# Page loads of the sample attention: issued by ScalarE instead of GpSimd, with ScalarE copying one key chunk in four instead of one in two

## The chip, the cores and the metric

The kernel runs on one core of one Trainium2 chip. The metric is the device time of one execution in microseconds (us). Times are medians of several runs; the profile is of one execution. The engines are PE (TensorE), DVE (VectorE), ACT (ScalarE), POOL (GpSimd) and SP (SyncE, which here only issues DMAs). ACT and POOL can issue DMAs as well.

## The reference

One inference step of a two-layer decoder: a prompt of 512 tokens and eight sample sequences of one new token each, which carry 2048 past tokens in paged caches (pages of 128 tokens, 256 float32 numbers a token for two key groups). Layer 0 is an attention layer with several branches. For the samples three of them are computed in the stage that the change touches:

```
o_slc = gathered_attention(qa, t, gather_rows(c_slc_k, ...), gather_rows(c_slc_v, ...), s, tbl_a)   # selected blocks
o_win, _ = dense_attention(qa, t, k_w, v_w, s_w, tbl_a, WINDOW)                                      # last 512 tokens
o_b = gathered_attention(qb, t, k_b, v_b, s_b, tbl_b)                                                # indexer-selected rows
```

Each is a softmax over `q . k * scale + bias(t - s)` with a mask, times the values. The kernel reads all 16 pages of each sequence for the branches called `slc` and `dsa` and masks what is not selected; the `win` branch reads four blocks of 128 tokens. The rest (projections, compression of keys and values, prompt attention, the convolution layer, norms) stands in other stages and is not touched.

## The kernel before, in words

The program is a row of stages with a barrier of all engines between them. The stage of the change is `stage_attend_samples` (from L1194). It goes through three kinds in the order `slc`, `win`, `dsa`. For each kind it first takes all keys of the eight sequences, then the softmax, then all values.

**Fills.** Keys and values come in fills of eight pages (1 MB; eight DMAs of 128 KB for the paged kinds, two of 512 KB for `win`). The list `fills` (L1212) has 72 of them: 16 key fills and 16 value fills for `slc`, 4 and 4 for `win`, 16 and 16 for `dsa`. There are eight slots (`SLOTS`): four in the tile `w`, four in `at_slots`. `fill(eng, n)` (L1247) makes engine `eng` wait until fill `n - 8` has been used up (`turned` for keys, `vused` for values) and then issue the DMAs. For a paged kind `load_pages` (L779) first reads eight page numbers into registers (L782, a TENSOR_LOAD) and then issues eight DMAs (L787). Even fills are issued by SP, odd ones by POOL. POOL does nothing else in the stage but two memsets (L1300, L1301).

**Keys.** A chunk `q` is two pages. PE transposes it with four matmuls into a PSUM bank (L1353; banks 3 and 4 in turn, `ps[:, 3 + q % 2]`), and signals `turned`. A copy out of PSUM into `at_kt` follows: by ACT (L1424, through the helper `keep_keys`) where `by_act[q]` holds, otherwise by DVE (L1275). Before chunk `q`, PE waits until the copy of chunk `q - 2` is done (L1347 to L1350). `by_act` is true for even `q`, so one bank is emptied by ACT and one by DVE. A sequence has eight chunks (`win`: two). After the chunks of sequence `s` PE runs the eight logit matmuls of sequence `s - 1` (`add_logits`, L1362). So the order is turn(0), turn(1), add(0), turn(2), add(1) and so on.

**Softmax.** After the last `add_logits` a chain over DVE and PE finds the maximum, and ACT takes the exponentials (L1434); further copies and transposes lead to the weights `at_pts`.

**Values.** PE multiplies the weights with the value pages (L1414), sequence by sequence, and signals `vused` after each fill.

The ACT program walks through `fills` in order (L1426): at each key fill it copies the chunks that are its own, at the last key fill of a kind it also waits for the exponentials. The order of every engine's work is written out by hand.

Of the kernel before, what the change touches and what calls it, by code (L numbers as in the profile page):

```python
# [778 lines left out]
def load_pages(k, sp, cache, dst, arrived, s, first, count):  # L779


    _, pages = k.nc.values_load_multi_w_load_instructions(k.pages[0:1, bass.ds(s * PG + first, count)], engines=[sp.engine], min_val=0, max_val=NPOOL - 1,  # L782
                                                          skip_runtime_bounds_check_because="a page table holds numbers of pages of the pool only")
    for g, page in enumerate(pages):
        src = cache[0, bass.ds(page, 1)]
        src = src.rearrange("o p g d -> (o p) (g d)") if len(src.shape) == 4 else src.rearrange("o p d -> (o p) d")
        sp.dma_start(dst[:, g, :], src).then_inc(arrived, 16)  # L787
# [406 lines left out]
def stage_attend_samples(k):  # L1194
# [13 lines left out]
    SLOTS = 8  # L1208
# [3 lines left out]
    fills = [(kind, kv, f) for kind in KINDS for kv in range(2) for f in range(NS * INFO[kind][1] // 8)]  # L1212
    fill_of = {what: n for n, what in enumerate(fills)}
    shows, seen = [], [0] * SLOTS
    for n, (kind, _, _) in enumerate(fills):
        seen[n % SLOTS] += 16 * (2 if kind == "win" else 8)
        shows.append(seen[n % SLOTS])


    chunk0, run0, total, runs_all = {}, {}, 0, 0  # L1220
    for kind in KINDS:
        chunk0[kind], run0[kind] = total, runs_all
        total += NS * INFO[kind][1] // 2
        runs_all += NS * (1 if kind == "win" else 2)
    by_act = [q % 2 == 0 for q in range(total)]
    acts = [sum(by_act[:q + 1]) for q in range(total)]
    dves = [q + 1 - acts[q] for q in range(total)]
    pts_done = {kind: sum(INFO[x][1] // 4 for x in KINDS[:i + 1]) for i, kind in enumerate(KINDS)}
    with ExitStack() as ctx:
# [13 lines left out]
        def slot(n):  # L1243
            b = n % SLOTS
            return (k.w[:, b, :] if b < 4 else more[:, b - 4, :]).rearrange("p (a d) -> p a d", d=256)

        def fill(eng, n):  # L1247
            if n >= SLOTS:

                kind, kv, f = fills[n - SLOTS]  # L1250
                if kv == 0:
                    eng.wait_ge(turned, chunk0[kind] + 4 * f + 4)
                else:
                    eng.wait_ge(vused, run0[kind] + (2 * f + 2 if kind == "win" else f + 1))
            kind, kv, f = fills[n]
            name = INFO[kind][2 + kv]
            if kind == "win":
                for i in range(2):
                    eng.dma_start(slot(n)[:, 4 * i:4 * i + 4, :], k.i[name][0, 2 * f + i].rearrange("(n p) g d -> p n (g d)", p=P)).then_inc(arrived[n % SLOTS], 16)
            else:  # L1260
                load_pages(k, eng, k.i[name], slot(n), arrived[n % SLOTS], f // 2, f % 2 * 8, 8)

        def keep_keys(eng, copy, kind, f, mine, kept):

            tb = INFO[kind][1] // 2
            for q in range(chunk0[kind] + 4 * f, chunk0[kind] + 4 * f + 4):
                if by_act[q] != mine:
                    continue
                s, c = divmod(q - chunk0[kind], tb)
                u = KINDS.index(kind) * NS + s  # L1270
                if u >= 2:

                    eng.wait_ge(used, u - 1)
                eng.wait_ge(turned, q + 1)
                copy(kt[:, s % 2, :, c * 256:(c + 1) * 256], ps[:, 3 + q % 2, :].rearrange("p (g q) -> p g q", g=G)).then_inc(kept, 1)  # L1275

        def place(copy, kind, sh, done):

            npg = INFO[kind][1]
            kb = npg // 4  # L1280
            for b in range(kb):
                copy(pts[:, 4 * sh:4 * sh + 4, b:npg:kb, 0:NH], ps[:, 5 + sh, b * P:(b + 1) * P].rearrange("p (c s h) -> p s c h", c=4, h=NH)).then_inc(done, 1)

        with nc.Block() as block:

            @block.sync
            def _(sp):
                for n in range(0, SLOTS, 2):
                    fill(sp, n)
                for i, kind in enumerate(KINDS):  # L1290
                    src = k.o[INFO[kind][5]]
                    sp.dma_start(vnew[:, i, :], (src[0, :, WIN - 1] if kind == "win" else src[0, :, 0]).rearrange("s g d -> s (g d)")).then_inc(vnew_in, 16)
                for n in range(SLOTS, len(fills), 2):
                    fill(sp, n)

            @block.gpsimd
            def _(pool):
                for n in range(1, SLOTS, 2):
                    fill(pool, n)
                pool.memset(pns[:, :, :], 0.0).then_inc(padded, 1)  # L1300
                pool.memset(pts[:, :, :, :], 0.0).then_inc(padded, 1)  # L1301
                pool.wait_ge(padded, 2)
                for n in range(SLOTS + 1, len(fills), 2):
                    fill(pool, n)

            @block.tensor
            def _(pe):
                for i, kind in enumerate(KINDS):
                    mixer, npg, _, _, ktile, _, _ = INFO[kind]
                    qp = (k.qpa, k.qpb)[mixer]  # L1310
                    NK, tb, u0 = npg * P, npg // 2, i * NS
# [109 lines left out]
            @block.scalar  # L1421
            def _(act):
                def copy(o, i):
                    return nc.scalar.activation(o, i, ACT.Copy)  # L1424

                for n, (kind, kv, f) in enumerate(fills):  # L1426
                    i, npg = KINDS.index(kind), INFO[kind][1]
                    if kv == 0:
                        keep_keys(act, copy, kind, f, True, kept_a)
                    if kv == 0 and f == NS * npg // 8 - 1:  # L1430
                        W = npg * P // 4
                        act.wait_ge(topped, i + 1)
                        for sh in range(2):
                            nc.scalar.activation(p[:, sh, 0:W], ps[:, sh, 0:W], ACT.Exp, bias=st[:, 1, sh:sh + 1], accum_out=st[:, 2, sh:sh + 1]).then_inc(exped, 1)  # L1434
                        for sh in range(2):
                            nc.scalar.activation(pn[:, sh:sh + 1], ps[0:32, 2, sh:sh + 1], ACT.Exp, bias=st[0:32, 1, sh:sh + 1]).then_inc(exped, 1)
                        act.wait_ge(pt_mm, 3 * i + 1)
                        act.wait_ge(vused, run0[kind])
                        act.wait_ge(padded, 2)
                        place(copy, kind, 0, pts_a)  # L1440
# [674 lines left out]
def build(nc, ins, outs):  # L2115
    with ExitStack() as ctx:
# [24 lines left out]
        with ExitStack() as layer0:  # L2141
# [23 lines left out]
            with ExitStack() as sample:  # L2165
                k.mask_s = k.sb("mask_s", [NS, PAST + 1], ctx=sample)
                k.hct = k.sb("hct", [P, CH], ctx=sample)
                k.msel = k.sb("msel", [NS * G, 33], ctx=sample)
                k.tabs = k.sb("tabs", [32, 2, NS * NH], ctx=sample)
                with ExitStack() as compressing:  # L2170

                    k.w1 = {"k": k.w[:, :, :].rearrange("p s (l n) -> p (s l) n", n=CH), "v": k.sb("w1_v", [P, CB, CH], ctx=compressing)[:, :, :]}
                    with ExitStack() as indexing:
                        k.qpi = k.sb("qpi", [P, NS * P], ctx=indexing)
                        k.zeros = k.sb("zeros", [P, P], ctx=indexing)
                        with k.stage():
                            stage_sample_queries(k)
                        with k.stage():
                            stage_index_prompt(k)
                        with k.stage():  # L2180
                            stage_index_sample(k)
                    with k.stage():
                        stage_compress(k, "k")
                    with k.stage():
                        stage_compress(k, "v")
                with k.stage():
                    stage_compressed_sample(k)
                with k.stage():
                    stage_attend_samples(k)
# [74 lines left out]
```

## Time and profile before

| | |
|---|---|
| median of 3 runs | 3661.54 us (3659.18 to 3661.61) |
| the profiled execution | 3659.18 us, span 3657.6 us |
| PE busy | 3126.3 us (85%) |
| DVE busy | 1323.0 us (36%) |
| ACT busy | 770.4 us (21%) |
| POOL busy | 250.3 us (7%) |
| stage of the change | 1632.9 to 1922.3 us of the span, 289.4 us |

The profile counts times from the start of the span. Rows with `q` behind the engine (SPq, ACTq) are instructions of its queue, which issue DMAs; they are not counted as busy. DMA share is how busy the 16 DMA engines were (it can read slightly over 1), GB/s what they moved. The column PEclk is the granted clock of PE as a share of 2.4 GHz.

### The profile page before, as it was taken

To read this page: it belongs to the slowest core of one execution; us is meant where nothing else is said; L and a number is where in the kernel's file an instruction comes from. 1 tells how busy PE (TensorE), PEld (TensorE's weight loads), DVE (VectorE), ACT (ScalarE), POOL (GpSimd) and SP (SyncE) were. 2 spreads that over 40 slices of the span, in tenths; PEclk is the share of its full clock that TensorE was granted. 3 is DMA by queue.
4 is the path that set the end of the run, shared out by engine and by line. 5 is a ranking of instruction groups with operands and counts; after the bars stand their busy time and mean duration, and the time that the engine had idled before them with its cause. 6 is when DMAs were issued, how large, how long until landed. Compare 5 with 4: busy or idle time off the path is not lost. (4 is left out here: it accounts for less than half of the span.)

```text
span 3657.6 us, 57769 instructions
## 1 busy us (share of the span) xinstructions
PE 3126.3 (85%) x22302; PEld 2692.6 (74%) x22302; DVE 1323.0 (36%) x2123; ACT 770.4 (21%) x1160; POOL 250.3 (7%) x412
## 2 busy tenths in 40 slices
PE   6759999999948897988886756987699999999796
PEld 2239999999934586874544545982499999999796
DVE  2032222222225475653225666220433333333323
ACT  0031111111102121202113433110322222221212
POOL 0000000000000000016341111000000000000000
PEclk7679999999969998989687877996799999999898
DMA  6954444444245532319772244329533333331621
GB/s 221 387 205 126 113 112 112 114 115 115 81 119 167 159 92 77 95 60 301 247 242 88 93 133 127 94 76 387 172 98 96 97 96 96 98 98 40 166 69 47
DMA packets 565177, 496.54 MB, mean 136 GB/s; under 512 B 36829, under 2 KB 478702, under 8 KB 563822
## 3 DMA queue, kind: packets, MB, share of 16 engines
q1 hardware_dynamic: 529384, 413.59, 37.9%
q0 software_dynamic: 21280, 63.86, 5.0%
q10 hardware_dynamic: 14400, 17.63, 1.4%
q8 instruction: 65, 1.06, 0.1%
q14 instruction: 48, 0.39, 0.0%
HBM read 454.77 MB, written 48.66 MB: 138 GB/s over the span
## 5 line engine op out<-in xcount | busy, mean ns | idle before, releaser
L246 PE MATMUL psum<-h_high,w_high 128*128 128x260 f32 x5184 | 1051.3, 284 | 97.4 <-DVE h_low L419 50.8
L246 PE MATMUL psum<-h_high,w_low 128*128 128x260 f32 x5184 | 1048.7, 284 | 0.0
L246 PE MATMUL psum<-h_low,w_high 128*128 128x260 f32 x5184 | 1047.8, 284 | 0.0
L246 PEld LDWEIGHTS psum<-h_high,w_high 128*128 128x128 f32 x5184 | 804.1, 190 | 103.6 <-issue 92.2
L246 PEld LDWEIGHTS psum<-h_high,w_low 128*128 128x128 f32 x5184 | 803.6, 189 | 0.0
L246 PEld LDWEIGHTS psum<-h_low,w_high 128*128 128x128 f32 x5184 | 802.1, 189 | 0.0
L232 DVE TENSOR_TENSOR w_low<-w,w_high 128x2048 fp32r<-128x2048 f32 x162 | 371.3, 2292 | 545.8 <-ACT w_high L227 545.8
L227 ACT ACTIVATE w_high<-w 128x2048 fp32r<-128x2048 f32 x162 | 309.6, 1911 | 460.4 <-PE psum L246 392.0
L290 PE MATMUL psum<-w,ada_c 128*32 128x512 f32 x768 | 157.8, 932 | 67.7 <-DMA w<-in_w_ada 64.9
L533 DVE COPY pj_out<-psum 128x260 f32<-128x260 f32 x66 | 28.3, 429 | 461.9 <-PE psum L246 461.9
L505 ACT ACTIVATE pj_out<-psum 128x260 f32<-128x260 f32 x66 | 25.6, 388 | 610.1 <-PE psum L246 610.1
L290 PEld LDWEIGHTS psum<-w,ada_c 128*32 128x32 f32 x768 | 20.7, 137 | 176.9 <-DMA w<-in_w_ada 164.5
L953 PE MATMUL psum<-w_v,cz_xtv 128*128 128x256 f32 x512 | 117.2, 390 | 0.0
L953 PE MATMUL psum<-w,cz_xtk 128*128 128x256 f32 x512 | 117.1, 390 | 0.0
L953 PEld LDWEIGHTS psum<-w_v,cz_xtv 128*128 128x128 f32 x512 | 115.3, 308 | 0.4
L953 PEld LDWEIGHTS psum<-w,cz_xtk 128*128 128x128 f32 x512 | 115.3, 308 | 0.4
L550 POOL DMA_DIRECT2D proj<-pj_out x66 | 35.9, 543 | 989.9 <-DVE pj_out L533 989.9
L309 DVE TENSOR_TENSOR adaT<-psum,vT 128x36 f32 x24 | 4.7, 196 | 268.3 <-PE psum L277 268.3
L1879 DVE TENSOR_TENSOR ou_t<-psum,adaT 128x8 f32<-128x8 f32 x32 | 5.3, 167 | 232.8 <-PE psum L246 232.8
L1275 DVE COPY at_kt<-psum 128x512 f32<-128x512 f32 x72 | 49.8, 692 | 105.4 <-PE psum L1353 105.4
L2045 DVE RECIPROCAL cv_parts<-cv_parts 128x520 f32<-128x520 f32 x16 | 54.4, 3403 | 78.9 <-ACT cv_parts L1999 78.9
L1424 ACT ACTIVATE at_kt<-psum 128x512 f32<-128x512 f32 x72 | 43.0, 597 | 178.8 <-PE psum L1353 178.8
(371 smaller groups left out, 2994.7 us busy)
## 6 DMA issues: line engine op xcount, KB each, us to landing
w<-in_w_ada SPq DMA_DIRECT2D x96, 1024.0 KB, 8.7
w<-in_w_in_att SPq DMA_DIRECT2D x65, 1024.0 KB, 5.7
w<-in_w_in_conv SPq DMA_DIRECT2D x64, 1024.0 KB, 6.2
proj<-pj_out POOLq DMA_DIRECT2D x66, 260.0 KB, 2.3
cz_pgk<-in_cache_nsa_cmp_k SPq DMA_DIRECT2D x128, 128.0 KB, 2.2
cz_pgv<-in_cache_nsa_cmp_v SPq DMA_DIRECT2D x128, 128.0 KB, 2.2
w<-in_w_out_att SPq DMA_DIRECT2D x16, 1024.0 KB, 5.9
w<-in_w_out_conv SPq DMA_DIRECT2D x16, 1024.0 KB, 6.0
```

Source lines behind the costliest of these rows:

```text
L227: act.activation(k.wh[:, s % 2, :], k.w[:, n % 4, :], ACT.Copy).then_inc(self.high, 1)
L232: dve.tensor_tensor(k.wl[:, s % 2, :], k.w[:, n % 4, :], k.wh[:, s % 2, :].bitcast(F32), ALU.subtract).then_inc(k.w_free, 1)
L246: mm = pe.matmul(k.psum[:, banks + hf, 0:HC], w[:, kt, :], x[:, kt, hf * HC:(hf + 1) * HC], start=(kt == 0 and m == 0), stop=(kt == KT - 1 ...
L290: mm = pe.matmul(ps[32 * a:32 * a + 32, c, :], c32[:, q * 4 + a, :], k.w[:, n % 4, a * 512:(a + 1) * 512], start=(q == 0), stop=(q == 3))
L505: nc.scalar.activation(out[:, s % 4, 0:HC], ps[:, (s % 4) * 2, 0:HC], ACT.Copy).then_inc(kept_a, 1)
L533: dve.tensor_copy(out[:, s % 4, HC:TC], ps[:, (s % 4) * 2 + 1, 0:HC]).then_inc(kept_v, 1)
L550: pool.dma_start(tile, out[:, s % 4, :]).then_inc(stored[s % 4], 16)
L953: mm = pe.matmul(ps[:, b, 0:CH], rows, w1[:, l, :], start=(l == 0), stop=(l == CB - 1))
L1275: copy(kt[:, s % 2, :, c * 256:(c + 1) * 256], ps[:, 3 + q % 2, :].rearrange("p (g q) -> p g q", g=G)).then_inc(kept, 1)
L1424: return nc.scalar.activation(o, i, ACT.Copy)
L1879: dve.tensor_tensor(t[:, s % 2, :], ps[:, b + 1, T - HC:HC], ada[:, 1:C9], ALU.mult).then_inc(step, 1)
L2045: dve.reciprocal(e[:, :], e[:, :]).then_inc(zrecip, 1)
```

## The change

The odd fills move from POOL to ACT. Four of them (fills 1, 3, 5, 7) stand at the head of ACT's program. Each later one stands in ACT's loop behind the copies of key fill `n`, where `n` is the fill whose slot it takes; for value fills `n`, where ACT has no copies, it stands alone. ACT copies every fourth key chunk (`q % 4 == 0`) and DVE the other three. SP's program and the arithmetic are the same.

```diff
-    by_act = [q % 2 == 0 for q in range(total)]
+    by_act = [q % 4 == 0 for q in range(total)]
...
             @block.gpsimd
             def _(pool):
-                for n in range(1, SLOTS, 2):
-                    fill(pool, n)
                 pool.memset(pns[:, :, :], 0.0).then_inc(padded, 1)
                 pool.memset(pts[:, :, :, :], 0.0).then_inc(padded, 1)
                 pool.wait_ge(padded, 2)
-                for n in range(SLOTS + 1, len(fills), 2):
-                    fill(pool, n)
...
+                for n in range(1, SLOTS, 2):
+                    fill(act, n)
                 for n, (kind, kv, f) in enumerate(fills):
                     i, npg = KINDS.index(kind), INFO[kind][1]
                     if kv == 0:
                         keep_keys(act, copy, kind, f, True, kept_a)
+                    if n % 2 and n + SLOTS < len(fills):
+                        fill(act, n + SLOTS)
                     if kv == 0 and f == NS * npg // 8 - 1:
                         W = npg * P // 4
                         act.wait_ge(topped, i + 1)
```

ACT in the key phase of `slc`, before. `at_kt` is the tile of transposed keys, `at_p` holds the weights; what an instruction waits for stands in brackets:

```order
L1421 UNCONDITIONAL_BRANCH [waits barrier_Pool_Activation_PE_DVE_SP_release]
L1424 ACTIVATE at_kt<-psum 128x2x256 [waits at_turned_11] x8
L1424 ACTIVATE at_kt<-psum 128x2x256 [waits at_turned_11,at_used_11] x24
L1434 ACTIVATE at_p,at_st<-psum,at_st 128x512 [waits at_topped_11]
L1434 ACTIVATE at_p,at_st<-psum,at_st 128x512
```

ACT in the same phase with the change, from the end of fill 9 on (its instructions have the line 1420 for the copies there):

```order
L787 DMA w<-in_cache_nsa_slc_k 128x256
L1420 ACTIVATE at_kt<-psum 128x2x256 [waits at_turned_11] x2
L782 TENSOR_LOAD pages [waits at_turned_11]
L787 ISA
...
L1420 ACTIVATE at_kt<-psum 128x2x256 [waits at_turned_11,at_used_11] x2
L782 TENSOR_LOAD pages [waits at_turned_11]
L787 ISA
L787 DMA at_slots<-in_cache_nsa_slc_k 128x256
```

Between each two copies of one sequence and the two of the next there now stand a load of page numbers and eight DMAs (each with an ISA row for its registers), and the load waits for the last chunk of the sequence.

DVE's copies in the key phase of `slc`, before and then with the change:

```order
L1442 UNCONDITIONAL_BRANCH [waits barrier_Pool_Activation_PE_DVE_SP_release]
L1275 COPY at_kt<-psum 128x2x256 [waits at_turned_11] x8
L1275 COPY at_kt<-psum 128x2x256 [waits at_turned_11,at_used_11] x24
L1450 TENSOR_REDUCE at_st<-psum 128x2 [waits at_used_11]
L1452 TENSOR_TENSOR at_st<-at_st,psum 32x2 [waits at_top_11]
```

```order
L1442 UNCONDITIONAL_BRANCH [waits barrier_Pool_Activation_PE_DVE_SP_release]
L1275 COPY at_kt<-psum 128x2x256 [waits at_turned_11] x12
L1275 COPY at_kt<-psum 128x2x256 [waits at_turned_11,at_used_11] x36
L1450 TENSOR_REDUCE at_st<-psum 128x2 [waits at_used_11]
L1452 TENSOR_TENSOR at_st<-at_st,psum 32x2 [waits at_top_11]
```

Thirty-two copies have become 48, at the same place in DVE's program.

## Rows read from the trace of the kernel before

**Rows 1.** Windows: stretch, length, busy PE, PEld, DVE, ACT, POOL, PEclk, DMA share, GB/s

```profile
1632.90:1922.30 289.40, 241.53 (x1909) 132.96 (x1909) 73.30 (x146) 49.39 (x99) 147.21 (x266) 0.81 0.82 262
1642.00:1704.20 62.20, 54.28 (x385) 32.04 (x384) 22.15 (x33) 19.11 (x32) 46.75 (x84) 0.96 1.07 348
```

**Rows 2.** Timeline of the stage's start: start, duration, engine, [idle before <-releaser]

```profile
1634.41 4.66 POOL L787 DMA_DIRECT2D w<-in_cache_nsa_slc_k  x8 [487.85 <-issue]
1643.13 0.60 ACT L1424 ACTIVATE at_kt<-psum 128x512 f32<-128x512 f32 x1 [14.98 <-PE psum L1353]
...
1655.19 0.30 POOL L1300 MEMSET at_pns<- 8x256 f32 x1
...
1657.74 0.86 PEld L1353 LDWEIGHTS psum<-const,at_slots 128*128 128x128 f32 x8 [0.84 <-DMA at_slots<-in_cache_nsa_slc_k]
```

**Rows 3.** Timeline of one sequence's keys at full clock

```profile
1665.16 1.09 PE L1353 MATMUL psum<-const,at_slots 128*128 128x128 f32 x8
...
1665.91 0.60 ACT L1424 ACTIVATE at_kt<-psum 128x512 f32<-128x512 f32 x1 [2.52 <-PE psum L1353]
1666.36 0.69 DVE L1275 COPY at_kt<-psum 128x512 f32<-128x512 f32 x1 [2.18 <-PE psum L1353]
...
1666.56 1.20 PE L1353 MATMUL psum<-const,at_slots 128*128 128x128 f32 x8 [0.31 <-ACT at_kt L1424]
...
1670.12 0.42 PEld L1353 LDWEIGHTS psum<-const,at_slots 128*128 128x128 f32 x4 [0.27 <-DVE at_kt L1275]
...
1670.71 0.16 PEld L1362 LDWEIGHTS psum<-at_kt,qpa 128*32 128x32 f32 x8 [0.17 <-issue]
...
1672.56 0.86 PEld L1353 LDWEIGHTS psum<-const,w 128*128 128x128 f32 x8 [0.84 <-issue]
```

**Rows 4.** Page loads: ACT's in 1165 to 1170 us, POOL's: min/median/max ns, starts

```profile
L782 ACTq TENSOR_LOAD <-pages x1: 547/547/547, 1165.1 to 1165.1; - x1
...
L787 ACTq DMA_DIRECT2D is_pages<-in_cache_dsa_idx_k x5: 359/361/361, 1165.8 to 1167.9; - x5
...
L787 ACTq DMA_DIRECT2D is_pages<-in_cache_dsa_idx_k x4: 359/362/362, 1167.9 to 1169.4; - x4
...
L787 POOL DMA_DIRECT2D w<-in_cache_nsa_slc_k x16: 536/536/545, 1660.2 to 1669.5; - x16
```

**Rows 5.** SP's issues in 1655 to 1704 us: min/median/max ns, starts

```profile
L787 SPq DMA_DIRECT2D w<-in_cache_nsa_slc_v x16: 332/430/1062, 1676.1 to 1688.7; - x16
```

**Rows 6.** Windows around waits of PE (columns as rows 1), and DVE's copies at half clock

```profile
1648.00:1650.00 2.00, 0.73 (x5) 0.42 (x4) 0.71 (x2) 0.60 (x1) 1.78 (x4) 1.00 1.08 351
1736.00:1738.00 2.00, 2.00 (x20) 0.95 (x12) 0.42 (x1) 0.00 (x0) 1.69 (x4) 0.50 1.12 360
1812.00:1818.00 6.00, 5.77 (x26) 4.31 (x24) 2.08 (x3) 1.93 (x4) 0.00 (x0) 0.55 0.14 37
...
1815.34 0.69 DVE L1275 COPY at_kt<-psum 128x512 f32<-128x512 f32 x1 [1.28 <-PE psum L1353]
...
1817.30 0.69 DVE L1275 COPY at_kt<-psum 128x512 f32<-128x512 f32 x1 [1.28 <-PE psum L1353]
```

**Rows 7.** Timeline: first exponentials of `slc` and of `win`, with ACT's idle time before

```profile
1707.30 0.69 ACT L1434 ACTIVATE at_p<-psum,at_st 128x512 f32<-128x512 f32 x1 [6.59 <-DVE at_st L1456]
...
1774.58 0.37 ACT L1434 ACTIVATE at_p<-psum,at_st 128x128 f32<-128x128 f32 x1 [3.70 <-DVE at_st L1456]
```

**Rows 8.** PE's waits for value data in the stage (total, times, longest), and two timeline rows

```profile
PE psum L1414 <- DMA at_slots<-in_cache_dsa_v: 5.0, 2, 3.1
...
PE psum L1414 <- DMA w<-in_cache_nsa_slc_v: 3.1, 3, 1.9
...
PE psum L1414 <- DMA at_slots<-in_cache_nsa_slc_v: 2.4, 1, 2.4
...
1735.41 1.93 PE L1414 MATMUL psum<-w,at_pts 128*32 128x256 f32 x16 [1.86 <-DMA w<-in_cache_nsa_slc_v]
...
1905.29 4.63 POOL L787 DMA_DIRECT2D at_slots<-in_cache_dsa_v  x8 [0.65 <-issue]
```

## The prediction

> **What bounds the kernel now.** I first read the windows of the stage that the change touches: 289.4 us of 3657.6, PE busy 241.5 of them, DMA share 0.82 [rows 1]. The stages stand between barriers and only this one is edited, so the forecast is this stage's change in length. In its first key phase the DMA share is 1.07 at 348 GB/s [rows 1]: the transfers run at full rate there, yet PE waits for data only twice in the part that I read (the longer visible one is 0.84 us at fill 4, [rows 2]). They run ahead, for the value slots. What sets the pace is a ring of PE and the two copying engines.
>
> The timeline of one sequence shows that ring [rows 3]. PE starts the first chunk at 1665.16, the copy starts 0.75 us later (1665.91) and takes 0.60 on ACT or 0.69 on DVE, and 0.05 after its end PE starts the chunk after next (1666.56). So a bank goes round in 1.40 us with ACT and 1.49 with DVE. The last chunk of the sequence starts at 1670.12 (4.96 after the first), the logit matmuls at 1670.71 (0.59 later), the next sequence at 1672.56 (1.85 later): 7.40 us a sequence, 62 us for eight, twice (`slc`, `dsa`). `win` has four times fewer chunks. Any delay of a copy lengthens the ring at once, since PE has only two banks.
>
> **What a fill costs ACT.** ACT issues page loads in another stage, which gives its own price [rows 4]: the load of page numbers starts at 1165.1, the first DMA at 1165.8, the fifth at 1167.9, the eighth at 1169.4, and it lasts 0.36. One fill is 1169.4 + 0.36 - 1165.1 = 4.7 us. POOL's DMAs take 0.536 each; its 16 of two fills start from 1660.2 to 1669.5 [rows 4]. SP's DMAs, where the transfers were full, had a median of 0.43 and a longest of 1.06 against a least of 0.33 [rows 5]; so a fill of ACT can be some 0.8 to 2 us longer where its queue is full. I take 4.7, since PE's slower pace asks for less than the transfers can give.
>
> Does the issue hold up ACT's copies? Its instructions stand in one row with them, and POOL, which has the same form before, began its first memset at 1655.19, though it had no wait of its own, only after four fills issued from 1634.41 on [rows 2]. I take the hold as full.
>
> **The key phases.** ACT's fill waits for the last chunk of a sequence, and the copy of the next sequence's first chunk is queued behind it. Who waits for that copy is PE, at the third chunk. With the start of the last chunk at 0: the chunk is turned at 0.75, the fill ends at 5.45, the copy at 6.05, PE goes on at 6.10. Without the fill the next sequence would start at 0.59 + 1.85 = 2.44 and its third chunk at 3.84. So each fill adds 2.26 us. The other half of the edit, three chunks of four on DVE, adds little by itself: DVE has 3 x 0.69 = 2.07 us of copies in the 2.5 us of four chunks, and walking through the eight chunks (the copies of the third, sixth and seventh now end 0.05 to 0.1 later) I get 5.11 in place of 4.96, 0.15 a sequence. Together **2.4 us a sequence at full clock**.
>
> The clock is the second part. PE would stand still from the end of its second chunk (2.44 + 0.45 + 0.45 = 3.34) to 6.10, 2.8 us in each sequence. In the trace a wait of 1.8 us left the clock at 1.00 (window 1648 to 1650, in which PE was busy 0.73 of 2 us), one of 1.86 after several smaller ones was followed by 0.50 (window 1736 to 1738, [rows 6, 8]). So at 2.8 us it will fall to 1.2 GHz at least in some sequences. At that level two chunks take 1.96 us (DVE's copies at 1815.34 and 1817.30, in a window of clock 0.55, [rows 6]), a chunk 0.98. A sequence is then 8 x 0.98 + 2 x 1.85 = 11.5 us, and the fill is hidden in it: it ends at about 1.1 + 4.7 = 5.8, when the next first chunk is just turned (0.98 + 3.7 + 1.1 = 5.8). So **4.1 us a sequence at half clock**. PE would be busy most of the rest of a sequence and climb again, so I take the middle, 3.3.
>
> The first sequence of a phase has no logit matmuls behind it: there a fill adds 6.10 - (0.59 + 1.40) = 4.1 and 0.15 at full clock; at half clock the third chunk comes 3.6 later and eight chunks take 2.8 longer, 6.5. Middle 5.3.
>
> The start of the stage is the largest single wait. ACT issues four fills before its first copy: 1632.9 + 4 x 4.7 = 1651.7, against the first copy at 1643.13 now [rows 2]. PE can do two chunks and then waits. Carried on: third chunk at 1652.6, eighth at 1655.9 (full) or 1657.5 (half), then the first block, and the third sequence starts at about 1667.6 or 1673.6 against 1657.74 now: **9.9 or 15.8 us**, middle 13, with the first block in it.
>
> Sum of `slc`: 13 and six more fills x 3.3 = 33 us. The eighth stands before the exponentials, where ACT is idle for 6.59 us [rows 7], so 4.7 is hidden. `dsa`: its slots are loaded ahead, so 5.3 and 6 x 3.3 = 25 us. `win`: four key fills, two of them odd; behind the first, PE waits from its third chunk on, 6.10 against 0.59 + 2 x 1.6 - 1.0 = 2.8, 3.3 us; behind the second stand the exponentials after 3.70 us of idle time [rows 7], 1.0 more. About 4 us.
>
> **The value phases** gain. ACT has no copies there, and it issues a fill in 4.7 us where POOL needs about 5.3 (4.63 and 0.65 of gap, [rows 8]). PE's waits for value data in the stage are 5.0, 3.1 and 2.4 us in total [rows 8]; if all of them go, 10.5 us, which is the bound from above. From below nothing, since the transfers of the 8.4 MB that are fetched during a value phase need 24 us at 348 GB/s whoever issues them. I take 5, half of the waits. The two memsets on POOL come earlier and nobody waits for them.
>
> **Sum.** 33 + 25 + 4 - 5 = 57 us. On the profiled execution's own time, 3659.18, that is 3716; the median of the runs before is 2.4 higher, which I split: **3717 us**. The ends: all at full clock with the whole gain of the values, 24.3 (9.9 + 6 x 2.4) + 18.7 (4.25 + 6 x 2.4) + 4 - 10.5 = 36.5 (3696); all at half clock with no gain, 40 (15.8 + 6 x 4.1) + 31 (6.5 + 6 x 4.1) + 4 = 75 (3734); with issues slowed by full queues (2 us in each of 13 blocks at full clock) 26 more on 42, 3727.
>
> **A rule of the Trainium skill.** The transfers are the same before and after: each fill moves 1.05 MB, which at 348 GB/s takes 3.0 us, against 4.7 us to issue it. The Trainium skill (DMA: Bandwidth & Descriptors, section on issuing engines not being separate DMA queues) says that another issuing engine only saves the sequencer's time for the issue, which is usually small beside the DMA itself. By that, moving the fills would change next to nothing. By the rows the issue is longer than the transfer, so the rule's "usually" does not hold here.
>
> **Rivals.**
> - *The issue does not hold ACT's copies* (its queue takes them beside the engine's work). Against it: POOL's memset [rows 2]. For it: no row of ACT shows a copy just behind an issue. Then only DVE's share (16 x 0.15 = 2.4 us) and the values remain: 3659.2 + 2.4 - 10.5 = 3651, **faster**. It decides if copies start within ACT's issue times, that is if a fill holds a copy by less than the 1.4 us that are free in a sequence. Chance 0.04.
> - *The move is neutral*, because the fills hold ACT where PE would have waited for data anyway. In the key phases PE's waits for data are only a few us, so this needs most of the 16 odd key fills to be hidden: 3659 to 3666, of which the part within the bound of no change gets 0.03. The rule above would end here too.
> - *The clock stays high* and the ring grows by 2.4 a sequence: 24.3 + 18.7 + 4 - 5 = 42, 3701. For it: the wait of 1.8 us that left it at 1.00. Chance 0.25.
> - *The clock stays low, or full queues stretch the issues*: 3730 to 3745. Chance 0.2.
> - *DVE becomes the bound.* 2.07 us of copies in 2.5 leave 0.4; it would need copies of over 0.83 us. Price 16 x 1 us, 3732 with the rest. Chance 0.03.
> - My own case, the mix of clocks, 3705 to 3730: 0.45.
>
> **How the numbers follow.** The slow cases hold 0.93 together; the two ends of no gain and gain 0.03 and 0.04. Changes under 0.2% (7 us) can't be told from none here. The range runs from 3685, below the case of the high clock, to 3745.
>
> **What would show it.** Right: in a sequence of `slc` keys ACT's eight DMAs stand between the copies of chunk 4 and of the next chunk 0, PE has a wait of 2 to 3 us with ACT's copy as its releaser at each third chunk, key phases some 25 to 33 us longer, the first ACT copy near 1652, last value fills issued earlier. Wrong: ACT copies inside the issue times; a PE wait ended by DVE or by a DMA instead; the clock at 1.00 through the key phases (then 3701); ACT's DMAs well over 0.36 us.

## The result: 1.7% slower, and the profile after

The kernel with the change takes 3724.27 us (median of 4 runs, 3720.07 to 3725.75), the kernel before 3660.36 us beside it (4 runs, 3658.89 to 3661.61). The ratio is 1.0173, with 95% interval 1.0155 to 1.0191: **64 us slower**. The forecast was 3717, the range 3685 to 3745.

The profiled execution after took 3727.13 us (span 3725.5), 68 us more than the profiled one before. The stage of the change went from 288.7 to 356.3 us, measured in both traces from SP's first DMA of the stage to its write of `vcmp_rows` that ends it. So the stage holds it all (67.6 us). The page after, its parts 1 and 3 (busy us and share; queue, packets, MB, share of 16 engines):

```profile
PE 3149.6 (85%) x22302; PEld 2711.4 (73%) x22302; DVE 1346.3 (36%) x2159; ACT 748.8 (20%) x1124; POOL 107.1 (3%) x148
...
q10 hardware_dynamic: 55488, 55.40, 4.6%
q0 software_dynamic: 7840, 26.10, 1.8%
```

q0 moved 63.86 MB before and q10 17.63; 37.8 MB, 36 fills of 1.05 MB, have changed queue. ACT's busy time even fell, because issuing a DMA is not counted as busy. PE's busy time rose from 3126.3 to 3149.6 us with the same 22302 matmuls, so some of them ran slower; it says nothing of the waits. The windows of the stage do (stretch, length, busy PE, PEld, DVE, ACT, POOL, PEclk, DMA share, GB/s): the whole stage, the keys of `slc`, the keys of `dsa`.

```profile
1635.30:1991.90 356.60, 266.58 (x1909) 153.91 (x1909) 96.44 (x182) 27.87 (x63) 3.75 (x2) 0.72 0.68 213
1645.00:1739.50 94.50, 63.70 (x384) 40.87 (x384) 32.38 (x48) 9.55 (x16) 0.00 (x0) 0.77 0.75 233
...
1855.00:1941.00 86.00, 62.42 (x371) 40.70 (x373) 32.47 (x48) 9.55 (x16) 0.00 (x0) 0.78 0.61 187
```

Against [rows 1]: the keys of `slc`, 62 us at clock 0.96 with the transfers at 348 GB/s, are now over 90 us at clock 0.77 and 233 GB/s. PE is busy two thirds of the time, and the transfers are no longer full. One sequence shows why (timeline of after: start, duration, engine, line, [idle before <-releaser]); it answers to [rows 3]:

```profile
1699.40 0.60 ACT L1420 ACTIVATE at_kt<-psum 128x512 f32<-128x512 f32 x1 [6.60 <-issue]
...
1700.06 1.09 PE L1349 MATMUL psum<-const,w 128*128 128x128 f32 x8 [2.42 <-ACT at_kt L1420]
...
1705.13 1.92 PE L1358 MATMUL psum<-at_kt,qpa 128*32 128x512 f32 x16
...
1705.94 3.81 ACTq L787 DMA_DIRECT2D w<-in_cache_nsa_slc_v  x8
...
1706.98 1.09 PE L1349 MATMUL psum<-const,w 128*128 128x128 f32 x8
1708.18 0.69 DVE L1275 COPY at_kt<-psum 128x512 f32<-128x512 f32 x1 [2.18 <-PE psum L1349]
1709.85 0.60 ACT L1420 ACTIVATE at_kt<-psum 128x512 f32<-128x512 f32 x1 [6.41 <-issue]
...
1710.50 1.09 PE L1349 MATMUL psum<-const,w 128*128 128x128 f32 x8 [2.43 <-ACT at_kt L1420]
```

PE turns the first two chunks of the next sequence from 1706.98 on. The first is ready about 0.75 us later, by the distance in [rows 3], but ACT issues eight DMAs from 1705.94 to 1709.75 and copies only at 1709.85; its idle time ends by "issue", it waited for no engine. DVE copied the second chunk at 1708.18, in time. PE gets its bank back at 1710.50, after 2.43 us. From third chunk to third chunk the sequences take 10.7 us on the mean (1677.51 to 1730.90 in five steps), against 7.40. The waits of PE, in the keys of `slc` (1645 to 1739) of after, and the same in the kernel before (1642 to 1704): total, times, longest.

```profile
PE psum L1349 <- ACT at_kt L1420: 27.8, 10, 9.3
...
PE psum L1349 <- DVE at_kt L1275: 2.5, 6, 0.5
```

```profile
PE psum L1353 <- ACT at_kt L1424: 5.7, 21, 0.6
```

The longest, 9.3 us, stands at the start of the stage (timeline of after), against 1643.13 for the first ACT copy in [rows 2]:

```profile
1636.02 8.83 ACTq L787 DMA_DIRECT2D w<-in_cache_nsa_slc_k  x16
...
1645.88 9.80 ACTq L787 DMA_DIRECT2D at_slots<-in_cache_nsa_slc_k  x16
...
1655.73 0.60 ACT L1420 ACTIVATE at_kt<-psum 128x512 f32<-128x512 f32 x1 [25.21 <-issue]
...
1656.38 4.48 PE L1349 MATMUL psum<-const,w 128*128 128x128 f32 x20 [9.30 <-ACT at_kt L1420]
```

Where the time went, by the events that bound each phase (the stage's start, the first exponentials of a kind, the first ACT copy of a kind, the stage's end), in us:

| phase | before | after | difference | predicted |
|---|---|---|---|---|
| start to exponentials of `slc` | 73.67 | 106.85 | +33.2 | +33 |
| to first ACT copy of `win` (values of `slc`) | 49.46 | 51.98 | +2.5 | -5 for both value phases |
| to exponentials of `win` | 17.82 | 22.78 | +5.0 | +4 |
| to first ACT copy of `dsa` | 37.90 | 38.01 | +0.1 | |
| to exponentials of `dsa` | 64.00 | 90.20 | +26.2 | +25 |
| to the end (values of `dsa`) | 45.81 | 46.45 | +0.6 | see above |
| stage | 288.7 | 356.3 | +67.6 | +57 |

### The profile page after: what moved, and what is told of

It reads as the page before. It is cut to its first block and busy times, and to the rows that moved or that the text cites. A ratio compares the mean times of both kernels' runs of the same rounds, so it can differ in the third digit from the quotient of the medians.

```text
span 3725.5 us, 57767 instructions
## 1 busy us (share of the span) xinstructions
PE 3149.6 (85%) x22302; PEld 2711.4 (73%) x22302; DVE 1346.3 (36%) x2159; ACT 748.8 (20%) x1124; POOL 107.1 (3%) x148
## 5 line engine op out<-in xcount | busy, mean ns | idle before, releaser
L1275 DVE COPY at_kt<-psum 128x512 f32<-128x512 f32 x108 | 73.0, 690 | 148.6 <-PE psum L1349 148.1
L1349 PE MATMUL psum<-const,w 128*128 128x128 f32 x320 | 63.3, 360 | 38.0 <-ACT at_kt L1420 34.6
L1349 PEld LDWEIGHTS psum<-const,w 128*128 128x128 f32 x320 | 48.8, 185 | 53.9 <-ACT at_kt L1420 39.4
```

What stands on the lines that cost most here:

```text
L1349: mm = pe.transpose(ps[:, 3 + q % 2, g * 256 + a * P:g * 256 + (a + 1) * P], slot(n)[:, at + a, g * P:(g + 1) * P], k.ident)
```

## The experiments

The theory: ACT's fills hold the key copy that is queued behind them, PE has only two banks and stands still, and its clock falls in part. The rivals: that DVE's larger share of the copies costs, that transfers from ACT's queue are slower or collide, that the loss is one long wait at the start and not the fills in the loop. "Stage" is the stage's length in the trace of the run, measured as above.

### The change in halves

Only the fills moved, the copies shared as before (an edit of the changed kernel, as those below where nothing else is said):

```diff
-    by_act = [q % 4 == 0 for q in range(total)]
+    by_act = [q % 2 == 0 for q in range(total)]
```

> The changed kernel, but ACT copies every second key chunk as in the kernel before: the fills alone are moved. Theory (ACT's page loads hold its key copies): nearly the whole loss stays, less DVE's longer ring of 0.15 us in each of 16 sequences: 3719 to 3724 us. Rival (three copies of four on DVE are what costs): most of the 64 us goes, 3660 to 3675.

Measured: 3722.25 us against 3658.88 beside it, ratio 1.0179 (1.0162 to 1.0196), stage 355.4.

Only the copies shared anew, in the kernel before:

```diff
-    by_act = [q % 2 == 0 for q in range(total)]
+    by_act = [q % 4 == 0 for q in range(total)]
```

> The kernel before, with only the other half of the change: ACT copies one key chunk in four, DVE three; POOL keeps its fills. Theory: 16 x 0.15 = 2.4 us over the kernel before, 3663. Rival (DVE's share costs): 3690 or more.

Measured: 3658.92 us, ratio 1.0002 (0.9992 to 1.0012), stage 288.2. The whole loss comes from the fills; at this share the copies cost nothing that can be measured, where 2.4 us had been expected.

### The four fills at the start on POOL again

Fills 1, 3, 5 and 7 are issued by POOL; since two queues then signal one slot, POOL's fills have semaphores of their own.

```diff
+    by_pool = [n % 2 == 1 and (n < SLOTS) for n, (kind, kv, f) in enumerate(fills)]
...
+                for n in range(1, SLOTS, 2):
+                    if by_pool[n]:
+                        fill(pool, n)
...
                 for n in range(1, SLOTS, 2):
-                    fill(act, n)
+                    if not by_pool[n]:
+                        fill(act, n)
```

> The changed kernel, but the first four odd fills (1, 3, 5, 7) are issued by POOL on semaphores of their own; ACT has all later ones. Theory: ACT's first copy comes at about 1643 as before in place of 1655.7, so 9 to 12 us less than with the change: 3712 to 3715. Rival (the start is bound by the landing of the first 8 MB whoever issues them): within 3 us of the changed kernel.

Measured: 3708.21 us, ratio 1.0130 (1.0113 to 1.0147), stage 346.1. On the same chip the kernel with the fills alone took 3722.25, so 14 us less by the times, more than the 9 to 12 that had been expected; by the stages of the traces it is 10 less than after. The timeline of this run:

```profile
1644.11 0.60 ACT L1432 ACTIVATE at_kt<-psum 128x512 f32<-128x512 f32 x1 [15.42 <-PE psum L1361]
...
1650.61 3.83 ACTq L787 DMA_DIRECT2D w<-in_cache_nsa_slc_k  x8
...
1654.49 0.60 ACT L1432 ACTIVATE at_kt<-psum 128x512 f32<-128x512 f32 x1 [6.02 <-issue]
...
1655.14 3.56 PE L1361 MATMUL psum<-const,w 128*128 128x128 f32 x16 [3.75 <-ACT at_kt L1432]
```

The first copy waits for PE again, at 1644.11, and the first fill in the loop then holds PE for 3.75 us. The start is 10 to 14 us of the 64; the rest stands behind it.

### The fallen clock

In each sequence of `slc` and `dsa` but the first, PE turns the identity 20 times more, into a bank that nobody reads, while it would wait, behind the transposes of the second chunk.

```diff
+                            if s and c == 1 and kind != "win":
+                                for _ in range(20):
+                                    pe.transpose(ps[:, 7, 0:P], k.ident, k.ident)
```

> The changed kernel with 16 extra transposes of a constant into an unused PSUM bank, after the second key chunk of each sequence but the first of slc and dsa, where PE waits for ACT's copy. They take 1.9 to 2.2 us at full clock, inside the wait of 2.4 to 3.4 us. Theory (part of the loss is the clock that falls in that wait): PE's clock stays at full level in the key phases and 10 to 20 us go: 3704 to 3714. Rival (the loss is the hold alone): no gain, or a few us more, 3724 to 3730.

(The run has 20 extra transposes a sequence, not the 16 of this text.)

Measured: 3709.68 us, ratio 1.0147 (1.0124 to 1.0171), stage 342.7: with more work, 13.6 us shorter than after. The intervals of the two ratios, this one and 1.0155 to 1.0191 of the change, overlap, so the times of the executions alone do not show the gain clear of noise; the traces show where it is. PE still waits for ACT's copy behind the extra transposes, 0.24 to 1.65 us in `dsa`, so these do not lengthen the sequences. Windows of the keys of `slc` and of `dsa` (columns as above):

```profile
1641.00:1730.50 89.50, 68.48 (x524) 47.42 (x523) 32.09 (x48) 9.55 (x16) 0.00 (x0) 0.92 0.79 245
1846.00:1926.00 80.00, 69.30 (x524) 47.94 (x523) 32.12 (x48) 9.56 (x16) 0.00 (x0) 0.96 0.64 200
```

The granted clock is 0.92 and 0.96 where it was 0.77 and 0.78, nearly always its upper level of 2.4 GHz. From the first ACT copy of `dsa` to its exponentials it is 82.5 us (1846.94 to 1929.46), against 90.2 after and 64.0 before. So in this one trace 18.5 of the 26.2 us in `dsa` are the hold as it is at full clock (the prediction's price for that was 18.7), and 7.7 the clock.

### The fill behind the copy that PE waits for

ACT issues the fill behind its copy of the next sequence's first chunk, and copies one chunk in eight, so that it has the rest of the sequence for it.

```diff
-    by_act = [q % 4 == 0 for q in range(total)]
+    by_act = [q % 8 == 0 for q in range(total)]
...
+                    for m in late:
+                        fill(act, m)
+                    late = []
                     if n % 2 and n + SLOTS < len(fills):
-                        fill(act, n + SLOTS)
+                        if kv == 0 and f < NS * npg // 8 - 1:
+                            late.append(n + SLOTS)
+                        else:
+                            fill(act, n + SLOTS)
```

> The changed kernel with the same fills on ACT, but each later key-phase fill is issued behind ACT's copy of the next sequence's first chunk, and ACT copies only that chunk (one in eight; DVE seven). Theory (what costs is the copy that stands behind the issue in ACT's program): the hold of 4 to 5 us falls into ACT's idle time; left are the start (12 us) and DVE's ring, up to 1 us in each of 16 sequences: 3675 to 3690. Rival (the transfers from ACT's queue themselves are slower or later): 3715 or more.

Measured: 3669.65 us, ratio 1.0031 (1.0021 to 1.0041), stage 299.6. The same instructions on the same engine, but the copies stand ahead (timeline):

```profile
1699.62 0.60 ACT L1420 ACTIVATE at_kt<-psum 128x512 f32<-128x512 f32 x1 [6.92 <-PE psum L1349]
...
1700.35 3.84 ACTq L787 DMA_DIRECT2D w<-in_cache_nsa_slc_v  x8
...
1707.14 0.60 ACT L1420 ACTIVATE at_kt<-psum 128x512 f32<-128x512 f32 x1 [6.92 <-PE psum L1349]
...
1707.87 3.81 ACTq L787 DMA_DIRECT2D at_slots<-in_cache_nsa_slc_v  x8
```

The eight DMAs still take 3.8 us, and a sequence takes 7.52 (1699.62 to 1707.14). That is less than the 3675 to 3690 that had been expected, since a sequence is 0.1 us longer than before and not up to 1. What is left over the kernel before is 11 us of stage: 9.2 up to the exponentials of `slc`, which is about the price of the start, and 2.9 from there to the exponentials of `win`, less 1.2 behind them. The run changes two things, the place of the fill and ACT's share of the copies; no run moves the fill alone.

### No copies on ACT at all

```diff
-    by_act = [q % 4 == 0 for q in range(total)]
+    by_act = [False for q in range(total)]
```

> The changed kernel with all 144 key copies on DVE; ACT has only the fills and the exponentials. Theory: neither the start nor the sequences are held, DVE's copies set the pace, 8 x 0.74 = 5.9 us and the 1.9 us of logit matmuls partly beside them, 7.5 to 8.4 us a sequence: 3660 to 3680. Rival (as above): 3715 or more.

Measured: 3657.50 us against 3657.45 beside it, ratio 1.0000 (0.9987 to 1.0013), stage 288.3. DVE copies all 144 chunks, and a sequence takes 7.63 us (timeline):

```profile
1679.98 1.09 PE L1349 MATMUL psum<-const,w 128*128 128x128 f32 x8
1679.98 10.22 ACTq L787 DMA_DIRECT2D w<-in_cache_nsa_slc_v  x12
...
1687.61 1.09 PE L1349 MATMUL psum<-const,at_slots 128*128 128x128 f32 x8
```

ACT issues all the fills of the change here, and none of PE's key copies waits behind them: the loss is gone, a little further than the 3660 to 3680 that had been expected. So transfers from ACT's queue cost nothing by themselves that can be measured. The Trainium skill (DMA: Bandwidth & Descriptors, section Issuing engines are not separate DMA queues) says that DMAs run on the same 16 DMA engines whichever engine started them, and that starting them on several engines saves only the sequencer's time, usually small beside the DMA. This run agrees with the first part, to 0.13%. The change itself does not agree with the second: with copies queued behind, the time of the issues was worth 64 us.

### Four banks in place of two

The key chunks go round banks 3, 4, 6 and 7, and PE waits for the copy of chunk `q - 4`.

```diff
-                copy(..., ps[:, 3 + q % 2, :]...).then_inc(kept, 1)
+                copy(..., ps[:, (3, 4, 6, 7)[q % 4], :]...).then_inc(kept, 1)
...
-                            if q >= 2:
-                                if by_act[q - 2]:
-                                    pe.wait_ge(kept_a, acts[q - 2])
+                            if q >= 4:
+                                if by_act[q - 4]:
+                                    pe.wait_ge(kept_a, acts[q - 4])
```

On the changed kernel:

> The changed kernel with the same four banks. Theory: PE needs ACT's held copy only at the fifth chunk of a sequence (about 1.9 us later than at the third) and has no ring behind it, so most of the 12 to 13 blocked sequences come back to about 7.6 us; the start and win stay late: 3675 to 3690. Rival (what costs is the transfers in ACT's queue, not the copies that wait behind them): 3715 to 3725.

Measured: 3676.40 us, ratio 1.0045 (1.0033 to 1.0058), stage 306.8. PE can turn four chunks before it needs the held copy; in this sequence 1.65 us of wait remain (timeline):

```profile
1710.68 1.50 PE L1348 MATMUL psum<-const,at_slots 128*128 128x128 f32 x12 [1.65 <-ACT at_kt L1419]
```

On the kernel before, without the change:

> The kernel before with four PSUM banks for the key chunks in place of two: PE waits for the copy of chunk q-4. Theory (the ring of two banks sets the pace of the key phases, 7.4 us a sequence): the pace goes down to what the transfers allow, 2.1 MB at 348 GB/s = 6.0 us, so 14 x 1.4 = up to 20 us less: 3640 to 3648. Rival (the transfers or DVE set it): within 3 us of the kernel before.

Measured: **3631.80 us, ratio 0.9925 (0.9906 to 0.9945)**, stage 261.6, faster than both kernels. A sequence of `dsa` takes 5.50 us (1816.51 to 1822.01) in place of 7.40, and PE is busy 30.6 of 33 us (timeline, then a window):

```profile
1816.51 3.71 PE L1352 MATMUL psum<-const,at_slots 128*128 128x128 f32 x32
...
1820.15 1.92 PE L1361 MATMUL psum<-at_kt,qpb 128*32 128x512 f32 x16
...
1822.01 3.17 PE L1352 MATMUL psum<-const,w 128*128 128x128 f32 x27
```

```profile
1816.00:1849.00 33.00, 30.63 (x267) 20.57 (x259) 15.92 (x24) 11.96 (x20) 24.92 (x47) 0.99 1.07 348
```

All eight chunks stand in one run of PE: the ring of [rows 3] was the limit of this kernel, and not the engine or the transfers. The gain, 27.1 us of stage, was more than the 20 expected. 16.6 of it are in the keys of `dsa` (47.4 us in place of 64.0) and 10.4 between the stage's start and the exponentials of `slc` (63.3 in place of 73.7). That `dsa` gains more because its slots are full when its keys begin, so that the transfers do not hold it to 6.0 us a sequence, fits with the 5.50 but was not tested.

Four banks and the fill behind the copy, together:

> Four PSUM banks for the key chunks, and fills on ACT behind the copy of the next sequence's first chunk. Theory: only the start (about 12 us) is left over the kernel before with four banks (3632): 3640 to 3650. Rival (fills on ACT cost wherever they stand): 3670 or more, as with four banks and the fills ahead of the copy (3676).

Measured: 3641.06 us, ratio 0.9954 (0.9936 to 0.9971), stage 270.5, that is 9 us over the four banks alone. 5.5 of them stand before the exponentials of `slc`, where the start is; the rest is spread over the later phases. Also with four banks, moving the fills only loses.

### The fills of `win`

The four odd fills of `win` are issued by POOL, all else as in the changed kernel.

```diff
+    by_pool = [n % 2 == 1 and (kind == "win") for n, (kind, kv, f) in enumerate(fills)]
```

> The changed kernel, but the four odd fills of win (33, 35, 37, 39) are issued by POOL. Theory: their DMAs of 512 KB held ACT until 1794.7 and with it the first key copy of win by 3.6 us; that goes: 3719 to 3722. Rival (the data of win was not there earlier anyway): no change, 3724.

Measured: 3724.53 us, ratio 1.0177 (1.0160 to 1.0194), stage 358.0: no gain, where one was expected. The reason for the try was this place of the trace after, where ACT's fill held the first copy of `win`:

```profile
1782.43 12.31 ACTq L1259 DMA_DIRECT2D at_slots<-in_state_nsa_win_v  x4
...
1792.23 0.69 DVE L1275 COPY at_kt<-psum 128x512 f32<-128x512 f32 x1 [4.55 <-PE psum L1349]
1794.84 0.60 ACT L1420 ACTIVATE at_kt<-psum 128x512 f32<-128x512 f32 x1 [46.13 <-issue]
1795.49 1.76 PE L1349 MATMUL psum<-const,w 128*128 128x128 f32 x7 [3.40 <-ACT at_kt L1420]
```

The hold of 3.40 us did go, but PE waited for value data ahead of it (timeline of the run):

```profile
1770.63 1.49 POOL L1265 DMA_DIRECT2D w<-in_state_nsa_win_k  x2 [2.87 <-PE psum L1422]
...
1776.56 1.94 PE L1422 MATMUL psum<-at_slots,at_pts 128*32 128x256 f32 x16 [5.17 <-DMA at_slots<-in_cache_nsa_slc_v]
...
1781.18 1.94 PE L1422 MATMUL psum<-at_slots,at_pts 128*32 128x256 f32 x16 [2.68 <-DMA at_slots<-in_cache_nsa_slc_v]
...
1795.25 0.60 ACT L1432 ACTIVATE at_kt<-psum 128x512 f32<-128x512 f32 x1 [48.86 <-PE psum L1361]
```

POOL is free and starts the keys of `win` at 1770.63, when ACT has not yet issued the last values of `slc`. In the changed kernel both stand in one row on ACT, in the order in which PE needs them. The pages that ACT issues for these values take longer to land here. The same DMAs in the changed kernel (from 1757 to 1792 us), then in this run (1755 to 1790), with the median us from issue to landing at the end of the line:

```profile
at_slots<-in_cache_nsa_slc_v ACTq DMA_DIRECT2D x16, 128.0 KB, 6.9
```

```profile
at_slots<-in_cache_nsa_slc_v ACTq DMA_DIRECT2D x16, 128.0 KB, 13.6
```

That the early 512 KB transfers took their place is inferred from this and from the order of issue.

### The value phases by themselves

An edit of the kernel before: ACT issues the odd fills of the value phases but those of `win`; key phases and start stay POOL's.

```diff
+    by_pool = [n % 2 == 1 and (n < SLOTS or kind == "win" or fills[n - SLOTS][1] == 0) for n, (kind, kv, f) in enumerate(fills)]
```

> The kernel before, but the eleven odd page fills that take the slot of a value fill (25 to 31, 45, 47, 65 to 71 but not those of win) are issued by ACT, which has no copies then; POOL keeps the others. My prediction gave the value phases a gain of 5 us: 3655. The traces say that the transfers run full there (share 1.08 to 1.10): then within 2 us of the kernel before, 3658 to 3662.

(There are ten such fills, as this list of them has it, not eleven.)

Measured: 3660.26 us, ratio 0.9997 (0.9986 to 1.0008), stage 293.0. The stage of this trace is 4.3 us longer than before, the whole span only 1.1: the other stages, which are the same, differ by 3 us between the two executions, so whole times can hide a change of that size. The same overtaking shows, once larger (timeline), and these pages of ACT land after a median of 12.8 us:

```profile
1733.68 1.52 POOL L1265 DMA_DIRECT2D w<-in_state_nsa_win_k  x2 [28.41 <-PE psum L1422]
...
1752.88 1.93 PE L1422 MATMUL psum<-at_slots,at_pts 128*32 128x256 f32 x16 [10.73 <-DMA at_slots<-in_cache_nsa_slc_v]
```

So a second run, also of the kernel before, keeps the order: ACT issues the fills of `win` that take the slot of a value fill too, and DVE copies all keys of `win`, so that nothing waits behind them.

```diff
+    by_pool = [n % 2 == 1 and (n < SLOTS or fills[n - SLOTS][1] == 0) for n, (kind, kv, f) in enumerate(fills)]
...
+    by_act = [q % 2 == 0 and not NS * PG // 2 <= q < NS * PG // 2 + NS * 2 for q in range(total)]
```

> The kernel before; ACT issues every odd fill that takes the slot of a value fill, those of win included, so that they stand behind the last value fills of slc in one queue; all key copies of win are on DVE, so that nothing waits behind ACT's issues. POOL keeps the other fills. In the run where POOL kept the fills of win, these went ahead of value fills of slc and PE waited 10.7 us for one. Theory: that wait goes, the value phases are bound by the transfers and gain about 1 us each: 3655 to 3661. If the prediction's 5 us of gain are there: 3650 to 3655. Rival (ACT's queue makes value fills late by itself): 3664 or more.

Measured: 3655.23 us against 3659.36, ratio 0.9988 (0.9977 to 0.9999), stage 285.7. The gain is 4 us by the times, 3 by the stage. The interval runs from 0.4 to 8.4 us, so it reaches almost to none and also holds the 5 us of the prediction. Moving the copies of `win` to DVE is part of this run. PE's waits for value data are 7.3 us in it, against 11.4 in the kernel before (total, times, longest):

```profile
PE psum L1422 <- DMA w<-in_cache_dsa_v: 3.0, 2, 1.8
PE psum L1422 <- DMA at_slots<-in_cache_nsa_slc_v: 2.9, 3, 1.9
PE psum L1422 <- DMA at_slots<-in_cache_dsa_v: 1.4, 2, 1.1
```

## Why the prediction was right, and where it was not

**The mechanism** is shown. Fills in front of copies: 64 us (the change). The same fills behind the copy that PE waits for: 12 us by the times, most of it at the start. No copies behind them: nothing. The rivals that have the issue beside ACT's work, or the move neutral, fell with the trace after: each copy behind a fill starts as the eighth DMA ends, and at the third chunk of every sequence of `slc` PE waits for it, 1.25 to 9.30 us.

**The price of a fill** was put at 4.7 us. It is some 0.65 for the page numbers and 3.81 for the DMAs, 4.5 together; the DMAs took up to 4.87 in some sequences. The four fills at the start took 20.4 us (1635.3 to 1655.7) in place of 18.8, so the first copy came at 1655.73 and not near 1652; 2.4 of that is only the stage's later start in this execution. The third sequence began 38.7 us after the stage's start (1674.00) against 24.8 before, 13.9 later; the prediction had 13.

**The hold in the loop**: 2.43 us of wait and 10.7 us a sequence, where 7.40 + 3.3 = 10.7 had been predicted, as the middle of two clocks. The two parts of the step were right, the hold and a clock that falls in some of the sequences (0.77 in the mean); that the mean of a sequence came out at the very middle of 2.4 and 4.1 is luck, since nothing in the rows fixed the share of either. The prediction's wait of 2.8 us is 2.43. Its case of a clock that stays high had 18.7 us for `dsa`; with the clock held up it was 18.5, in sequences of 9.6 to 11.4 us, so this agreement is in part chance too.

**DVE's part** did not show. The 0.15 us a sequence, 2.4 in all, measured as 1.0002 (0.9992 to 1.0012), 0.7 us with an interval from -3 to 4. It is too small to matter in the sum.

**Two readings of the rows** were off. The prediction took the 0.84 us at fill 4 for a wait for data; the same 0.84 stands before the first chunk of other sequences with "issue" behind it [rows 3], and PE itself did not wait there. Its one wait for data between 1642 and 1704 us is this one, in the timeline of the kernel before; it is also the wait of 1.8 us that left the clock at 1.00:

```profile
1650.55 1.09 PE L1353 MATMUL psum<-const,w 128*128 128x128 f32 x8 [1.82 <-DMA w<-in_cache_nsa_slc_k]
```

And PE's waits for value data before are 11.4 us, since 0.9 for `w` in the values of `dsa` belongs to the three sums of [rows 8]. Neither moves the forecast by more than half a microsecond.

**The step that failed is the gain of the value phases, 5 us.** The values of `slc` took 1.0 us less (from the first weights in `at_pns` to the last sum in `oS`, 38.8 and 37.8), those of `dsa` 0.6 more, and ahead of the first key copy of `win` 3.5 us were lost, which the prediction had not seen: ACT's fills of `win` are 512 KB each, four of them held ACT from 1782.43 to 1794.74. The prediction had counted on POOL's slower issue as the cause of PE's waits for data [rows 8], and taken half of them. The waits did become less, 8.3 us in place of 11.4, so this much of the step was there. But around PE's waits the transfers are full either way. One window in the values of `slc` after, and one of the kernel before (columns as above):

```profile
1765.00:1775.00 10.00, 7.37 (x86) 3.73 (x82) 1.27 (x3) 0.00 (x0) 0.00 (x0) 1.00 1.10 349
```

```profile
1728.00:1738.00 10.00, 6.95 (x75) 3.23 (x74) 0.85 (x2) 0.00 (x0) 6.34 (x12) 0.87 1.08 353
```

349 and 353 GB/s: who issues can matter little while the share is at 1.1. In the values of `dsa` the waits for data fell by 1.7 us (5.9 to 4.2), and the phase still became longer, because PE was busy for 2.4 us more at a lower granted clock. From the first weights to the last sum, before and after:

```profile
1883.10:1921.20 38.10, 31.43 (x304) 14.58 (x304) 3.81 (x12) 0.00 (x0) 17.20 (x32) 0.79 0.69 221
```

```profile
1952.70:1991.20 38.50, 33.81 (x304) 15.81 (x304) 3.57 (x10) 0.00 (x0) 0.00 (x0) 0.68 0.69 219
```

The prediction had worked out the clock for the key phases only. Its lower bound, nothing, was nearer to what happened than its 5 us. The value phases by themselves could give 3 to 4 us in the run that keeps the order and lets no copy wait, so the gain is not refuted there; in the changed kernel ACT's fills of `win` and the clock took more than it. The value phases and what follows them, +3.2 in place of -5, are 8.2 us of the 10.6 between the sum of 57 and the stage's 67.6; the other 2.4 came from the two paged key phases and `win` (33.2 + 26.2 + 5.0 = 64.4 against 62). The medians are 63.9 us apart, less than the stages, since the profiled execution after is 2.9 us above its median and the one before 1.2 below.

**What the stage's 67.6 us are**, as far as runs tell: the start 10 (14 by the times), the fallen clock 13.6, the phases from the values of `slc` to the exponentials of `win` 7.5 (2.5 and 5.0 in the table), and the rest, about 36, the hold at full clock. Of this 18.5 are in `dsa`, as measured, and some 18 in `slc` behind its start: 33.2, less 10 for the start, less 4.8 for the clock (the phase took 102.1 us with the clock held up). These parts come from one trace of each run and are good to a few us.

## What to carry to other kernels

ACT was busy for 21% of the time and yet not free to issue DMAs: issue time is not counted as busy, and what stood behind it in ACT's program waited. Look at the instruction behind the issue, and at who waits for it. Where that is the engine at the limit, with two buffers between them, what the buffers do not cover lands on the path, here about 2.4 of a fill's 4.5 us at full clock. Place the issue behind the copy that is waited for, or take the copies off that engine, or widen the ring; here the wider ring was worth more (29 us gained) than any place for the issue. [rows 3] hold a sign of it: a bank goes round in 1.40 us, and in that time PE turns two chunks, one in each bank, for which it needs about 0.46 us each (eight in 3.71 with four banks).

## What the runs showed that was not expected

- With four PSUM banks between the transposes and the copies, eight chunks and their logit matmuls went from 7.40 to 5.50 us, with the same copies of 0.60 and 0.69 us.
- More work on PE made the stage shorter: 280 extra transposes in the waits (20 in each of 14 sequences) raised the granted clock from 0.77 and 0.78 to 0.92 and 0.96 and took 13.6 us off the stage in the trace.
- With the transfers full, DMAs of 512 KB that a free engine issued early went beside the 128 KB pages that PE needed first. The pages took a median of 13.6 and 12.8 us to land, against 6.9 in the changed kernel, where ACT issued both kinds in the order of need, and PE waited 5.17 us in one run and 10.73 in the other.
- A full queue shows in the issue times: eight DMAs of ACT took 3.81 us in the key phases, 9.22 in the value phase of the run with POOL's `win` fills, and four of 512 KB took 12.31.
